# Gated recurrence: level products moved between the projection units, and a tail in two groups

## What was changed

The gate and value projections are written out unit by unit (eight each). Behind gate unit n come the products and updates of level n // 2 for group n % 2, behind value unit n those of level 4 + n // 2. Level 8 follows the last unit. Levels 0 to 3 use banks 0 to 3, later ones banks 4 to 7. GpSimd computes all decay products once, ahead of level 1. The value banks are evacuated after the levels, by ScalarE and VectorE. In the tail, sums, root, reciprocal and spread are done for four heads at a time.

The diff; lines inside the unchanged product loop, and longer runs of removed lines of the tail, are left out:

```diff
@@ -2924,18 +2924,6 @@
             def _(dve):
                 for h in range(H):
                     m["fk"] = done("dve", dve.tensor_scalar(k[:, h, :], k[:, h, :], lbn[:, h:h + 1], None, ALU.mult))
-            silu_columns(gz, 0, 3 * D)
-            silu_columns(gz, 4, 3 * D + HALF)
-            gated = npt[0] + 2
-            ready = proj_rows(w[:, 2 * D:3 * D], KC, D)
-
-            @block.scalar
-            def _(act):
-                act.wait_ge(a_used, ready)
-                for t in range(NT):
-                    for h in range(2):
-                        m["v"] = done("act", act.activation(v[:, t, h * HALF:h * HALF + HALF], bank[2 * t + h][:, :], ACT.Copy))
-
 
             def blocks(z, g, seg):
 
@@ -2945,19 +2933,33 @@
                 n = 4 * T >> l
                 return tot[l - 1][:, g * 2 * n:(g + 1) * 2 * n].rearrange("p (b e) -> p b e", e=2), n
 
-            for l in range(9):
-                seg = 1 << max(l - 1, 0)
+            def level_bank(l, g):
+                return bank[(0 if l < 4 else 4) + 2 * (l % 2) + g]
+
+            @block.gpsimd
+            def _(pool):
+                pool.wait_ge(dve_done, m["f"])
+                for l in range(1, 8):
+                    if l > 1:
+                        pool.wait_ge(pool_done, m["tot"])
+                    tv = tot[l - 1][:, :].rearrange("p (b e) -> p b e", e=2)
+                    m["tot"] = done("pool", pool.tensor_tensor(out=tot[l][:, :], in0=tv[:, :, 0], in1=tv[:, :, 1], op=ALU.mult))
+
+            def level_products(l, groups):
 
                 @block.tensor
                 def _(pe):
                     if l == 0:
+                        pe.wait_ge(pt_read, queries)
+                    if l == 4:
                         pe.wait_ge(pt_read, gated)
-                    for g in range(2):
+                    for g in groups:
                         pe.wait_ge(dve_done, m["fk"] if l == 0 else m["up", l - 1, g])
                         if l >= 2:
                             pe.wait_ge(pool_done, m["upk", l - 1, g])
-                            pe.wait_ge(dve_done, m["cp", l - 2, g])
-                        o = bank[4 + 2 * (l % 2) + g]
+                            if l not in (4, 5):
+                                pe.wait_ge(dve_done, m["cp", l - 2, g])
+                        o = level_bank(l, g)
...
                         m["a", l, g] = done("pe", ins)
 
+            def level_update(l, groups):
+                seg = 1 << max(l - 1, 0)
+
                 if 1 <= l < 8:
                     @block.gpsimd
                     def _(pool):
-                        for g in range(2):
+                        for g in groups:
                             pool.wait_ge(pe_done, m["a", l, g])
                             if l == 1:
                                 pool.wait_ge(dve_done, m["fk"])
+                                pool.wait_ge(pool_done, m["tot"])
                             tv, n = pairs_of(l, g)
                             kv = blocks(k, g, seg)
                             if l > 1:
-                                pool.wait_ge(pool_done, m["tot", l - 1, g])
+                                pool.wait_ge(pool_done, m["upk", l - 1, g])
                             m["upk", l, g] = done("pool", pool.tensor_tensor(
                                 out=kv[:, :, 0, :], in0=kv[:, :, 0, :], in1=tv[:, :, 1:2].to_broadcast((P, n, seg)), op=ALU.mult))
-                            m["tot", l, g] = done("pool", pool.tensor_tensor(
-                                out=tot[l][:, g * n:(g + 1) * n], in0=tv[:, :, 0], in1=tv[:, :, 1], op=ALU.mult))
 
                 @block.vector
                 def _(dve):
                     if l == 0:
                         dve.wait_ge(dve_done, m["fk"])
                         dve.wait_ge(pool_done, m["zero"])
-                    for g in range(2):
-                        if l == 8:
-                            continue
+                    if l == 2:
+                        dve.wait_ge(pool_done, m["tot"])
+                    for g in groups:
                         dve.wait_ge(pe_done, m["a", l, g])
                         if l == 0:
                             m["up", l, g] = done("dve", dve.tensor_tensor(q[:, hs[g], :], q[:, hs[g], :], f[:, hs[g], :], ALU.mult))
                         else:
                             qv = blocks(q, g, seg)
-                            if l > 1:
-                                dve.wait_ge(pool_done, m["tot", l - 1, g])
                             tv, n = pairs_of(l, g)
                             left = tv[:, :, 0:1].to_broadcast((P, n, seg))
+                            dve.wait_ge(dve_done, m["up", l - 1, g])
                             m["up", l, g] = done("dve", dve.tensor_tensor(qv[:, :, 1, :], qv[:, :, 1, :], left, ALU.mult))
                         if l < 7:
                             if l:
@@ -3014,105 +3017,232 @@
                             m["cp", l, g] = done("dve", dve.copy_predicated(
                                 corner[:, hs[g], :, :].rearrange("p h t c -> p (h t) c"),
                                 mask[:, l, :].bitcast(U32).unsqueeze(1).to_broadcast((P, 8, 64)),
-                                bank[4 + 2 * (l % 2) + g][:, :].rearrange("p (n c) -> p n c", c=64)))
+                                level_bank(l, g)[:, :].rearrange("p (n c) -> p n c", c=64)))
+
+            def corners_out(l):
 
                 @block.scalar
                 def _(act):
                     for g in range(2):
-                        o = bank[4 + 2 * (l % 2) + g]
+                        o = level_bank(l, g)
                         if l == 6:
                             act.wait_ge(dve_done, m["cp", 6, g])
                             act.wait_ge(pool_done, m["zero"])
                             for z in halves:
                                 act.activation(at[z, hs[g], 0:3:2, z], corner[z, hs[g], :, :], ACT.Copy)
-                        elif l == 7:
+                        else:
                             act.wait_ge(pe_done, m["a", l, g])
                             m["cp", l, g] = done("act", act.activation(at[0:64, hs[g], 0:3:2, 64:P],
                                                                        o[0:64, :].rearrange("p (h t c) -> p h t c", h=4, t=NT), ACT.Copy))
-                        elif l == 8:
-                            act.wait_ge(pe_done, m["a", l, g])
-                            m["cp", l, g] = done("act", act.activation(at[:, hs[g], 1, :], o[:, :].rearrange("p (h c) -> p h c", h=4),
-                                                                       ACT.Copy))
+
+            A0, AW = open_units(KC)
+            R0 = npt[0]
+            npt[0] += 4
+            gated = npt[0] + 2
+            for n in range(KC):
+
+                @block.sync
+                def _(sp):
+                    sp.wait_ge(a_lo_done, A0 + n + 1)
+                    sp.dma_start(raw_a[:, (A0 + n) % 4, :].rearrange("p (k n) -> p k n", k=KC),
+                                 w[:, 3 * D + n * P:3 * D + n * P + P].rearrange("(k p) n -> p k n", p=P)
+                                 ).then_inc(a_loaded[(A0 + n) % 4], 16)
+
+                @block.scalar
+                def _(act):
+                    hi_unit(act, 0, n + 2, AW, A0)
+                    if n % 2:
+                        act.wait_ge(a_used, A0 + n + 5)
+                        act.activation(gz[:, n - 1:n + 1, :], bank[4 + n // 2 % 2][:, :].rearrange("p (u t) -> p u t", u=2),
+                                       ACT.Silu).then_inc(pt_read, 1)
+
+                @block.vector
+                def _(dve):
+                    lo_unit(dve, 0, n + 2, A0)
+
+                @block.tensor
+                def _(pe):
+                    if n % 2 == 0:
+                        pe.wait_ge(pt_read, R0 + n // 2 + 1)
+                    pe.wait_ge(a_lo_done, A0 + n + 5)
+                    for kc in range(KC):
+                        wc = slice(kc * P, kc * P + P)
+                        for j, (wp, xp) in enumerate(PASSES):
+                            ins = pe.matmul(bank[4 + n // 2 % 2][:, n % 2 * T:n % 2 * T + T], (hi_a, lo_a)[wp][:, (A0 + n) % 4, wc],
+                                            (act_hi, act_lo)[xp][:, kc, :], start=(kc == 0 and j == 0), stop=(kc == KC - 1 and j == 2))
+                    ins.then_inc(a_used, 1)
+
+                level_products(n // 2, (n % 2,))
+                level_update(n // 2, (n % 2,))
+
             root_table()
-
+            B0, BW = open_units(KC)
+            for n in range(KC):
+
+                @block.sync
+                def _(sp):
+                    sp.wait_ge(a_lo_done, B0 + n + 1)
+                    sp.dma_start(raw_a[:, (B0 + n) % 4, :], w[n * P:n * P + P, 2 * D:3 * D]).then_inc(a_loaded[(B0 + n) % 4], 16)
+
+                @block.scalar
+                def _(act):
+                    hi_unit(act, 0, n + 2, BW, B0)
+
+                @block.vector
+                def _(dve):
```

(131 more changed lines are left out.)

## What the kernel has to compute

```python
def _hgrn2(x, w_in, w_out, norm_gain, lb):      # H = 8 heads, K = V = 128, T = 256
    zq, zf, zi, zg = jnp.split(x @ w_in, 4, axis=-1)
    q = silu(zq)
    log_f = logaddexp(log(lb), log1p(-lb) + log_sigmoid(zf))
    k = (1 - lb) * sigmoid(-zf)
    # per head, for every pair of tokens s <= t:
    #   a[t, s] = sum_c q[t, c] * k[s, c] * exp(sum of log_f[c] over s+1..t)
    #   o[t]    = sum_s a[t, s] * zi[s]
    o = o * rsqrt(mean(o * o, axis=-1) + 1e-6) * norm_gain * silu(zg)
    return o @ w_out
```

## Baseline

| what | value |
|---|---|
| three runs | 2263.54, 2258.48, 2261.75 us; median 2261.75 |
| profiled execution | 2262.66 us, span 2260.9 us |
| busy over the span | TensorE 95%, VectorE 69%, ScalarE 54%, GpSimd 8% |
| first columns of the mixer's input (f, k, q, gate: 576 matmuls of 256 columns) | 70.78 us on the chain |
| the same, one matmul | 0.123 us |
| low half of a unit on VectorE (L351), one | 1258 ns |
| high half of a unit on ScalarE (L345), one | 1055 ns |
| level update of q on VectorE (L3010), one | 1090 ns |
| masked copy on VectorE (L3014), one | 737 ns |
| reciprocal on VectorE (L3085), one | 1742 ns |
| evacuation of a bank on ScalarE, one | about 600 ns |

### One profiled run, no edit

How to read it: one execution, slowest core, us unless ns; L and a number is a source line. 1 busy time by engine, 2 the same in 40 slices (tenths; PEclk the granted TensorE clock), 3 DMA queues, 4 the chain that set the end, 5 groups by cost and what they waited for, 6 DMA issues and landing times.

```text
span 2260.9 us, 36946 instructions
## 1 busy us (share of the span) xinstructions
PE 2147.5 (95%) x13279; PEld 1830.1 (81%) x13279; DVE 1557.8 (69%) x2477; ACT 1226.1 (54%) x1738; POOL 185.3 (8%) x192
## 2 busy tenths in 40 slices
PE   7999988999999988999999998799999999979997
PEld 6888878888888876888888887578878888967885
DVE  6766683777677765677777765787778665567775
ACT  6555721655565465655465546865556554426552
POOL 1001041000000020000000010010002002051000
PEclk9999998999999998999999999999999999989998
DMA  7664520566476631577566634067647664615762
GB/s 223 195 186 129 150 86 1 173 184 191 140 217 187 173 101 48 173 224 232 171 206 184 186 103 143 21 184 212 181 139 230 190 182 112 186 38 179 211 186 75
DMA packets 474481, 358.07 MB, mean 158 GB/s; under 512 B 13661, under 2 KB 440057, under 8 KB 474393
## 3 DMA queue, kind: packets, MB, share of 16 engines
q1 hardware_dynamic: 470112, 344.83, 51.8%
q0 software_dynamic: 3808, 11.83, 1.7%
q10 hardware_dynamic: 472, 0.20, 0.0%
HBM read 355.73 MB, written 1.07 MB: 158 GB/s over the span
## 4 chain that ended last, share of the span: by engine, by line
PE 85%; DVE 8%; ACT 5%; issue 1%; DMA 1%; POOL 0%; DVEq 0%; ACTq 0%; POOLq 0%
PE bank L931 29%; PE bank L957 21%; PE bank L933 15%; PE bank L428 5%; PE bank L478 5%; DVE lo_a L351 2%; ACT arena L2735 1%; PE bank L602 1%; PE bank L1161 1%; PE bank L585 1%; DVE stat L738 1%; DVE x_res L560 1%; ACT hi_a L345 1%; PE bank L2974 1%; PE bank L1600 0%
## 5 line engine op out<-in xcount | busy, mean ns | idle before, releaser
L931 PE MATMUL bank<-act_split,hi_a 128*128 128x512 f32 x2816 | 1002.5, 399 | 2.8 <-DVE act_split L637 2.8
L933 PE MATMUL bank<-act_split,lo_a 128*128 128x256 f32 x2816 | 790.3, 281 | 0.0
L351 DVE TENSOR_TENSOR lo_a<-raw_a,hi_a 128x1024 fp32r<-128x1024 f32 x484 | 577.5, 1232 | 152.3 <-ACT hi_a L345 148.7
L931 PEld LDWEIGHTS bank<-act_split,hi_a 128*128 128x128 f32 x2816 | 529.1, 188 | 133.6 <-issue 4.3
L345 ACT ACTIVATE hi_a<-raw_a 128x1024 fp32r<-128x1024 f32 x484 | 495.8, 1055 | 118.1 <-PE bank L933 57.0
L933 PEld LDWEIGHTS bank<-act_split,lo_a 128*128 128x128 f32 x2816 | 531.7, 189 | 7.0 <-issue 0.7
L899 DVE TENSOR_REDUCE hf<-bank 128x256 f32<-128x512 f32 x176 | 121.6, 691 | 311.7 <-PE bank L933 311.7
L868 ACT ACTIVATE hi_b<-raw_b 128x1024 fp32r<-128x1024 f32 x176 | 186.4, 1059 | 198.1 <-PE bank L957 198.1
L957 PE MATMUL bank<-hi_b,h_hi 128*128 128x512 f32 x704 | 276.6, 393 | 0.5
L957 PE MATMUL bank<-lo_b,h_hi 128*128 128x512 f32 x704 | 275.9, 392 | 0.0
L957 PE MATMUL bank<-hi_b,h_lo 128*128 128x512 f32 x704 | 273.9, 389 | 0.0
(11 more groups left out here) (455 smaller groups left out, 2461.9 us busy)
## 6 DMA issues: line engine op xcount, KB each, us to landing
raw_a<-in_ffn_w_gate SPq DMA_DIRECT2D x176, 512.0 KB, 5.2
raw_a<-in_ffn_w_up SPq DMA_DIRECT2D x176, 512.0 KB, 6.2
raw_b<-in_ffn_w_down SPq DMA_DIRECT2D x176, 512.0 KB, 3.6
raw_a<-in_hgrn_w_in SPq DMA_DIRECT2D x32, 512.0 KB, 4.8
raw_a<-in_even_w_in SPq DMA_DIRECT2D x24, 512.0 KB, 4.3
raw_a<-in_nsa_w_in SPq DMA_DIRECT2D x16, 512.0 KB, 4.7
raw_a<-in_even_w_out SPq DMA_DIRECT2D x8, 512.0 KB, 4.2
raw_a<-in_odd_w_out SPq DMA_DIRECT2D x8, 512.0 KB, 4.4
```

What stands on the lines that cost most here:

```text
L351: dve.tensor_tensor(lo_a[:, slot, :], raw_a[:, slot, :], hi_a[:, slot, :].bitcast(F32), ALU.subtract).then_inc(a_lo_done, 1)
L931: pe.matmul(parts[:, :].rearrange("p (m t) -> p m t", m=2), hi_a[:, n % 4, w], act_split[:, :, k, :], start=(k == 0), stop=False)
L933: return pe.matmul(parts[:, 0:T], lo_a[:, n % 4, w], act_hi[:, k, :], start=False, stop=(k == KC - 1))
```

## Forecast, written ahead of the run

TensorE was taken to set the time around the change, except in the nine levels. Removed waits 12.3 us, less 1 for the end, plus 5.5 from the tail, gave 16.8 us saved: 2245 us, range 2239.5 to 2252.

## Timing with the edit

New time over old: 0.9937, so faster.

The changed kernel takes 2247.51 us in the median of 11 runs, against 2262.37 us for the kernel before in 11 runs beside them. The ratio is 0.9937, with a 95% interval of 0.9923 to 0.9951: some 14.3 us gained (11.1 to 17.4); the medians lie 14.9 us apart. The profiled executions have spans of 2260.9 and 2248.0 us.

What follows compares the result with a forecast made beforehand.

Steps and rivals of the forecast that it cites:

- the first term: Levels woven behind projection units: 12.3 us of TensorE waiting removed, less 1 us for the chain behind the last unit.
- the second: Tail from first output product to output projection, in two groups: 5.5 us saved of 19.8.
- TensorE stays the limit and nearly all of the 12.3 us goes.: Woven turns of about 4 us TensorE: VectorE needs 3.1, GpSimd 1.26, ScalarE under 2, so the 12.3 us waiting nearly vanishes.
- 1 us for the end: Behind the last unit: last update, level 8 of the second group and two VectorE evacuations before the outputs, charged 1 us.
- The rest, 12.3 us, is TensorE waiting: Nine separate levels: of 32.9 us, eighteen group products take about 20.6; TensorE waits for the remaining 12.3.
- mostly: Separate levels: TensorE waits mostly for GpSimd, busy 28.1 of 33 us, 1.26 us per key update plus next level's totals.
- The tail, stepped through to 13.3 us: Two-group tail: outputs and first sums end at 7.0, second sums 8.8, second reciprocal 11.2, first low half 13.3; saves 6.5 us.
- The hedge from 6.5 down to 5.5 us: Tail: 6.5 us saved with spread products at full clock, only 3.8 at half clock (spread ending at 16); 5.5 taken.
- The way to the other side, narrow products at half clock,: Woven projections: 64-column products cost the clock, 65 us of work grows by some 65, to about 2310; slower given 0.03.

## Afterwards

### Why the prediction was right, and where it was off

The main cause of the gain is that TensorE no longer waits between the nine levels. Before, the levels stood alone for 32.9 us; TensorE was busy for 21.7 of them and waited for 11.2. Woven behind the projection units, their updates run under the next unit, and 0.65 us of waiting is left. The stretch from the first projection matmul to the first output product fell from 125.44 to 115.85 us, and with the weaving alone and the old tail it was 115.82. The second cause is the tail in two groups, 19.78 to 13.50 us. Together they are 15.9 us, where 16.8 was forecast; the median came to 2247.5 us, 14.9 below the kernel before, where 2245 was forecast. The total is closer than its terms: the first term was 1.7 us too high and the second 0.8 too low.

- **"TensorE stays the limit and nearly all of the 12.3 us goes."** The mechanism was right: no idle time from 1885 to 1998 us. The size was not: 12.3 less 1 us for the end was forecast, 9.6 came. The term that was left out is the price of passing from a projection unit to the level products and back. The sixteen units ahead of the weaving took 47.8 us, the eight gate units 24.3 and the eight value units 23.5, together 95.63 instead of 92.57 us, 3.06 more. One group's products at 1.08 instead of 1.15 us gave 1.0 back, and the end 0.4. With both groups' products behind every second unit, so half the passages, each pair of units with its products got 0.32 to 0.36 us shorter.
- **"The rest, 12.3 us, is TensorE waiting."** It was 11.2 us of waits and 1.1 us of products at a lowered clock: two of the eighteen ran between 1990 and 1994 us, at a granted clock of 0.57, and kept TensorE busy for 3.57 us instead of 2.3. The sum holds even so, as the woven products ran at 1.00.
- **The waits were put down "mostly" to GpSimd.** That names only the first of two limits. With nothing changed but the decay products computed ahead, off GpSimd's chain, the levels fell from 32.87 to 27.63 us, and then VectorE, with 25.2 us of busy time and no idle time ahead of its updates, set the pace. Taking the totals off GpSimd's chain was worth 5.2 us; the weaving covers both limits.
- **The tail, stepped through to 13.3 us.** It took 13.50. The second root's reciprocal was to end 11.2 us behind the first output product and ended after 11.4. The output projection was to wait only for the first low half; that ended after 13.35 us, as stepped, but the second group's spread, which stands ahead of the projection on TensorE, ended last, after 13.39. The hedge from 6.5 down to 5.5 us was for spread products that might still run at 1.2 GHz. They ran at a granted clock of 1.00, 2 us per group, and 6.3 us were gained. That was decided ahead of the tail: with the new tail behind unwoven levels, the second group's spread took 3.35 us at a clock of 0.57 and the tail 14.8 us.
- **That the clock could link the two parts was not said.** The terms were added as if independent, each at its full size. With the old tail, the weaving alone took its 16 spread matmuls from 7.20 to 4.67 us. By themselves the two parts gain 12.15 and 5.0 us, together 15.9.
- **The way to the other side, narrow products at half clock,** did not come: 1.00 was granted from 1933 to 1998 us. The Trainium skill ("TensorE: Matmul & The Clock Gate", "What's actually happening") says that the clock gate is set by how busy the engine has been of late. By that rule, the trace agrees: the clock held through woven narrow products without pauses and fell in the pauses of the separate levels (0.57 from 1990 to 1994 us, after six microseconds of which TensorE was busy for 2.6) and behind the waits for root and reciprocal.

### What to carry to other kernels

A chain of small steps between three engines can be put behind pieces of a long dense stage. It paid here with the partners' work well below the length of a turn: of the 4.0 us of a turn with a value unit, VectorE was busy for 2.7 and GpSimd for 1.6. What must be priced is TensorE's passage between the two kinds of work, here 0.32 to 0.36 us there and back, which argues for fewer and larger visits: half as many made the stretch another 3.6 us shorter. When a pause of TensorE is removed, look at the granted clock of the stage that comes after it: here 2.5 of the 12.15 us that the weaving alone gave lay in the tail, which it did not touch. And two changes that both shorten the same half-clock period do not add up: 12.15 and 5.0 us apart, 15.9 together.

### What the runs showed of the hardware that was not expected

The granted clock fell inside the separate levels too, though TensorE was partly busy all the time. Windows of the kernel before:

```profile
1974.11:1990.00 15.89, 8.92 (x256) 8.04 (x256) 14.18 (x15) 2.06 (x4) 12.14 (x9) 1.00 0.02 6
1990.00:1994.00 4.00, 3.57 (x64) 3.37 (x64) 2.66 (x4) 0.00 (x0) 4.00 (x6) 0.57 0.01 4
1994.00:2006.98 12.98, 9.17 (x180) 8.32 (x178) 9.54 (x12) 4.18 (x7) 12.97 (x17) 1.00 0.00 1
```

TensorE was busy for 8.9 of 15.9 us ahead of the fall, and for 2.6 of the last 6 (1984 to 1990 us). The fall seems to have cost nothing there: in the kernel with the new tail alone, where the levels ran at 0.90 on average and TensorE was busy for 22.5 us in them, they took 32.8 us, as before. With the decay products computed ahead (20.45 of 27.63 us busy) the mean over the levels was 1.00.

VectorE and GpSimd slow each other where they overlap, and they did so before as well: VectorE's update of q took from 0.69 us to 1.69 there. The timelines of the changed kernel, VectorE and then GpSimd (start us, us, engine, line, operation):

```profile
1990.09 0.69 DVE L3013 TENSOR_TENSOR arena<-arena 128x512 f32<-128x512 f32 x1 [1.33 <-PE bank L2976]
1990.70 0.74 DVE L3017 COPY_PREDICATED arena<-arena,bank 128x512 f32<-128x512 uint32 x1
1991.34 1.45 DVE L351 TENSOR_TENSOR lo_a<-raw_a,hi_a 128x1024 fp32r<-128x1024 f32 x1
...
1994.71 2.07 DVE L351 TENSOR_TENSOR lo_a<-raw_a,hi_a 128x1024 fp32r<-128x1024 f32 x1
```

```profile
1990.14 1.57 POOL L2994 TENSOR_TENSOR arena<-arena 128x512 f32<-128x512 f32 x1 [2.46 <-PE bank L2976]
1994.15 1.56 POOL L2994 TENSOR_TENSOR arena<-arena 128x512 f32<-128x512 f32 x1 [2.44 <-PE bank L2971]
```

The key update on GpSimd takes 1.6 us where it starts 0.05 us behind VectorE's 0.69 us update, and 1.04 at its shortest in the kernel before. The low half that begins 1.0 us before GpSimd ends takes 2.07 us, the one that begins 0.37 us before it 1.45; the median before was 1.22. The Trainium skill ("SBUF — State Buffer", "SBUF: two separate sides") says that the port pair the two engines share is an exclusive lock for a whole instruction, taken by whichever starts first, a GpSimd operation or a VectorE one with two SBUF inputs against a GpSimd one that reads SBUF; the other blocks. By that rule, the trace agrees to within 0.15 us: the delays are 0.85, 0.23 and some 0.5 us, where 1.0, 0.37 and 0.64 us of the other's instruction were left. It cost nothing here, since a turn of 4.0 us had room for it.
